# A sixth pair of weight halves from the middle of the kernel on, in a decoder layer on eight cores

**Profile.** One profiled execution on the slowest core, in us unless ns is written; L12 is line 12 of the kernel. 1 busy time (PEld: TensorE's weight loads), 2 busy tenths in 40 slices (PEclk: granted clock), 3 DMA queues, 4 the chain that ended last, 5 costly groups with the idle time before them and its releaser, 6 DMA issues.

```text
span 325.7 us, 4893 instructions; the slowest of 8 cores (316.5 to 325.7 us)
## 1 busy us (share of the span) xinstructions
PE 310.4 (95%) x1826; PEld 262.3 (81%) x1826; DVE 256.8 (79%) x376; ACT 206.5 (63%) x272; POOL 25.8 (8%) x30
## 2 busy tenths in 40 slices
PE   6999989999999999999989999999799999999991
PEld 5787889998998898978879764577688888888981
DVE  1699996467637679696778997979899898999965
ACT  3799472238816887467457325478487878877861
POOL 0000100000000000100124803400000000000002
PEclk9999999999999999999968999999799999999998
DMA  6999954219999988999942999999999999999801
GB/s 154 279 295 331 344 187 173 66 23 272 238 165 313 252 268 250 311 220 340 328 154 64 278 296 328 342 329 336 321 317 327 342 337 334 294 330 333 321 2 64
DMA packets 26834, 83.53 MB, mean 257 GB/s; under 512 B 3483, under 2 KB 6939, under 8 KB 26812
## 3 DMA queue, kind: packets, MB, share of 16 engines
q1 hardware_dynamic: 26668, 83.10, 81.8%
q10 hardware_dynamic: 144, 0.13, 0.1%
HBM read 82.14 MB, written 1.08 MB: 256 GB/s over the span
## 4 chain that ended last, share of the span: by engine, by line
PE 61%; DVE 19%; DMA 12%; issue 3%; ACT 2%; POOL 1%; SPq 1%; DVEq 0%; POOLq 0%; ACTq 0%
PE banks L511 14%; PE banks L512 14%; PE banks L513 13%; DMA w_raw<-in_w 9%; DVE w_lo L954 8%; DMA x_raw<-in_xT 3%; PE banks L505 3%; PE banks L506 3%; PE banks L504 3%; DVE sqacc L991 2%; DVE features L1005 2%; PE banks L785 1%; PE banks L867 1%; PE banks L657 1%; PE banks L658 1%
## 5 line engine op out<-in xcount | busy, mean ns | idle before, releaser
L954 DVE TENSOR_TENSOR w_lo<-w_raw,w_hi 128x1024 fp32r<-128x1024 f32 x104 | 126.6, 1249 | 21.8 <-ACT w_hi L1405 21.4
L1405 ACT ACTIVATE w_hi<-w_raw 128x1024 fp32r<-128x1024 f32 x104 | 108.1, 1059 | 50.0 <-PE banks L513 21.6
L511 PE MATMUL banks<-w_hi,features 128*128 128x512 f32 (+1 forms) x296 | 107.8, 364 | 2.2 <-DVE features L1332 1.9
L512 PE MATMUL banks<-w_lo,features 128*128 128x512 f32 (+1 forms) x296 | 104.8, 354 | 0.0
L513 PE MATMUL banks<-w_hi,features 128*128 128x512 f32 (+1 forms) x296 | 104.4, 353 | 0.0
L511 PEld LDWEIGHTS banks<-w_hi,features 128*128 128x128 f32 x296 | 56.1, 190 | 13.0 <-DVE features L1332 2.3
L513 PEld LDWEIGHTS banks<-w_hi,features 128*128 128x128 f32 x296 | 56.1, 189 | 8.1
L512 PEld LDWEIGHTS banks<-w_lo,features 128*128 128x128 f32 x296 | 56.1, 190 | 7.5 <-issue 0.7
L1405 ACT ACTIVATE w_hi<-w_more 128x1024 fp32r<-128x1024 f32 x18 | 18.8, 1059 | 8.8 <-DMA w_more<-in_w 6.1
L504 PE MATMUL banks<-features,w_hi 128*128 128x320 f32 (+2 forms) x80 | 24.4, 305 | 0.0
L505 PE MATMUL banks<-features,w_lo 128*128 128x320 f32 (+2 forms) x80 | 24.3, 304 | 0.0
(11 more groups left out here) (233 smaller groups left out, 435.4 us busy)
## 6 DMA issues: line engine op xcount, KB each, us to landing
w_raw<-in_w SPq DMA_DIRECT2D x109, 512.0 KB, 10.2
w_more<-in_w SPq DMA_DIRECT2D x19, 512.0 KB, 10.4
x_raw<-in_xT SPq DMA_DIRECT2D x7, 512.0 KB, 10.8
tail<-in_w SPq DMA_DIRECT2D x6, 512.0 KB, 10.4
rs_b<-in_w SPq DMA_DIRECT2D x6, 512.0 KB, 10.8
w_raw<-in_w SPq DMA_DIRECT2D x7, 128.0 KB, 9.3
x_raw<-in_xT SPq DMA_DIRECT2D x2, 256.0 KB, 4.8
bias<-dist_scratch_near SPq DMA_DIRECT2D x4, 128.0 KB, 6.2
```

What stands on the lines that cost most here:

```text
L511: pe.matmul(dst, act(0), w_hi[:, s, c], start=first, stop=False)
L512: pe.matmul(dst, act(0), w_lo[:, s, c], start=False, stop=False)
L954: dve.tensor_tensor(w_lo[:, s, :], raw_at(u), w_hi[:, s, :].bitcast(F32), ALU.subtract).then_inc(w_lo_done, 1)
L1405: act.activation(w_hi[:, s, :], raw_at(u), ACT.Copy).then_inc(w_hi_done, 1)
```

**Timings so far.**

| | before |
|---|---|
| median of 3 runs | 329.04 us (327.02 to 329.18) |
| the profiled execution's own time, and the span of its slowest core (2) | 327.47 us, 325.7 us |
| spans of cores 0 to 7 | 321.9, 318.5, 325.7, 317.4, 318.3, 321.3, 316.5, 320.4 us |
| busy on core 2: TensorE, VectorE, ScalarE, GpSimd | 310.4, 256.8, 206.5, 25.8 us |
| transfers on core 2 | 83.53 MB, mean 257 GB/s |

**Computes.**

```python
def reference(x, ...):
    h = rmsnorm(x, norm_mix_g[l])
    z = h @ w_in[l]                       # one projection: four mixers and their gates
    y_a = gmlp_spatial_gate(a_u, a_v, ...) @ w_a_out[l]
    y_b = (b_b * causal_short_conv(b_c * b_x, b_conv[l])) @ w_b_out[l]
    y_c = dilated_mixture(c_q, c_k, c_v, rel_bias) @ w_c_out[l]   # groups 0, 1, 2 of attention
    y_d = multiscale_pool(d_z, d_w[l], d_scale[l]) @ w_d_out[l]
    g = jax.nn.sigmoid(gates).reshape(B, S, N_BRANCH, D_MODEL)
    merged = g[:, :, 0] * y_a + g[:, :, 1] * y_b + g[:, :, 2] * y_c + g[:, :, 3] * y_d
    x = x + merged @ w_o[l]
    h2 = rmsnorm(x, norm_ff_g[l])
    x = x + jnp.square(jax.nn.relu(h2 @ w_ff1[l])) @ w_ff2[l]     # 4096 wide
    return rmsnorm(x, final_g)
```

**Change tried.** From the unit behind PV2 on (PV2 is the product of attention group 2), the first 2048 columns of `kv_area`, where group 2's numerators lay until then, hold a sixth pair of halves. Units before take over the slot of five units back, units behind it that of six back, and at the mark where the sixth pair enters, two units are made instead of one. What lay there later (squares for a norm, the final gain row) moves to `late`; the gain row (`gfin`) is loaded by a transfer that waits for the merged gates and stands ahead of unit E_0.0, not at PV2. The residual's second half is split ahead of the refill of mark F_0.1 on both engines.

```diff
+SIXTH = ORDER[U["G2_1", 0]] + SLOTS + 1
+def slot_freed(i):
+    return i - SLOTS if i < SIXTH else None if i == SIXTH else i - SLOTS - 1
...
+SLOT = dict(zip(SPLIT, split_slots()))
+REFILLS = {i: [j for j in range(SLOTS, len(SPLIT)) if slot_freed(j) == i or (j == SIXTH and slot_freed(j - 1) == i)] for i in range(len(SPLIT))}
...
+            ... ("w_sixth", 0, [P, 2, UNIT], F32R))
...
-        sq_out, gfin_b, x2, x3, x_own, x3g = part(0), part(2), part(4), part(6), part(8), part(14)
+        x2, x3, x_own, x3g = part(4), part(6), part(8), part(14)
+        sq_out, gfin_b = ((lambda c, i=i: late[:, i + c.start // HALF, c.start % HALF:c.start % HALF + c.stop - c.start]) for i in (4, 6))
...
+        def hi_at(u):
+            return w_hi[:, SLOT[u], :] if SLOT[u] < SLOTS else w_sixth[:, 0, :]
+        def lo_at(u):
+            return w_lo[:, SLOT[u], :] if SLOT[u] < SLOTS else w_sixth[:, 1, :]
...
             reached(sp, "PV2")
             sp.dma_start(x_own, x_own_in).then_inc(tail_in, 16)
-            sp.dma_start(gfin_b, gfin.partition_broadcast(P)).then_inc(tail_in, 16)
-            raws(U["G2_1", 0] + SLOTS + RAW_SLOTS, N_UNITS)
+            raws(U["G2_1", 0] + SLOTS + RAW_SLOTS, U["E_0", 0])
+            sp.wait_ge(half_merged, 4)
+            sp.dma_start(late[:, 6:8, 0:HALF], gfin.partition_broadcast(P).rearrange("p (a b) -> p a b", a=2)).then_inc(gfin_in, 16)
+            raws(U["E_0", 0], N_UNITS)
...
             def refill(*marks_):
                 for m in marks_:
                     for u, freed_by in enumerate(FREED_BY):
-                        if freed_by == m and u in ORDER and ORDER[u] + SLOTS < len(SPLIT):
-                            low(SPLIT[ORDER[u] + SLOTS])
+                        if freed_by == m and u in ORDER:
+                            for i in REFILLS[ORDER[u]]:
+                                low(SPLIT[i])
...
                 if kind == "X":
                     residual_low(1)
+                    refill("F_0.1")
...
                 else:
                     refill(marks_[0])
+                    if step == ("F", 0, 0):
+                        continue
```

More of the change, by code:

```diff
@@ L137, with split_slots @@
 ORDER = {u: i for i, u in enumerate(SPLIT)}
+SIXTH = ORDER[U["G2_1", 0]] + SLOTS + 1
+def slot_freed(i):
+    return i - SLOTS if i < SIXTH else None if i == SIXTH else i - SLOTS - 1
+def split_slots():
+    slots = []
+    for i in range(len(SPLIT)):
+        slots.append(i % SLOTS if i < SLOTS else SLOTS if slot_freed(i) is None else slots[slot_freed(i)])
+    return slots
+SLOT = dict(zip(SPLIT, split_slots()))
+REFILLS = {i: [j for j in range(SLOTS, len(SPLIT)) if slot_freed(j) == i or (j == SIXTH and slot_freed(j - 1) == i)] for i in range(len(SPLIT))}
 GROWN, MORE = U["G3_1", 2], 5
@@ L190, in build @@
         feat, late = area("feat_area", 2 * KT * COLS, ("features", 0, [P, 2, KT, COLS], F32R), ("late", 0, [P, 2 * KT, COLS], F32))
-        x_sb, qk, p2, pt2, kT1, kT0, rel_wide, v2, v1, v0, o2, v2T, tail = area(
+        x_sb, qk, p2, pt2, kT1, kT0, rel_wide, v2, v1, v0, o2, v2T, tail, w_sixth = area(
             "kv_area", 8192, ("x_raw", 0, [P, KT, WIN], F32), ("qk", 0, [P, 2, 2, 4, P], F32R), ("p2", 0, [P, 4, FAR], F32),
@@ L196, in build @@
             ("kT0", 3328, [P, 2, K0_TOKENS], F32), ("rel_wide", 3840, [BUCKETS + 1, 2, 3 * HEADS, ROWS], F32R), ("v2", 3840, [P, 8, WIDTH], F32), ("v1", 5888, [P, 5, WIDTH], F32),
-            ("v0", 7168, [P, 2, WIDTH], F32), ("o2", 7680, [P, WIDTH], F32), ("v2T", 5888, [P, 2, WIN], F32), ("tail", 0, [P, 8192], F32))
+            ("v0", 7168, [P, 2, WIDTH], F32), ("o2", 7680, [P, WIDTH], F32), ("v2T", 5888, [P, 2, WIN], F32), ("tail", 0, [P, 8192], F32), ("w_sixth", 0, [P, 2, UNIT], F32R))
         squares, diag, dist_sb, onehot_sb, onehot_r, bias, bias2, v1T, w_more = area(
@@ L278, in build @@
         head_hi, head_lo = sem("head_hi"), sem("head_lo")
-        tab_in, ident_in, onehot_in, pen_in, mix_in, tail_in = sem("tab_in"), sem("ident_in"), sem("onehot_in"), sem("pen_in"), sem("mix_in"), sem("tail_in")
+        tab_in, ident_in, onehot_in, pen_in, mix_in, tail_in, gfin_in = sem("tab_in"), sem("ident_in"), sem("onehot_in"), sem("pen_in"), sem("mix_in"), sem("tail_in"), sem("gfin_in")
         consts_set, dw_zero, ws_masked = sem("consts_set"), sem("dw_zero"), sem("ws_masked")
@@ L304, in build @@
         dve_step, act_step, pool_step = sem("dve_step"), sem("act_step"), sem("pool_step")
-        MIX_DMAS, TAIL_DMAS = 6, 2
+        MIX_DMAS = 6
         def residue(ap, r, first=0, last=BLOCKS):
@@ L471, in _ @@
                 pool.tensor_tensor(merged[n], merged[n], gate_at(b, n), ALU.add).then_inc(half_merged, 1)
+            pool.wait_ge(gfin_in, 16)
             for n, (c, _) in enumerate(FINAL):
                 pool.wait_ge(x3_set, n + 1)
-                pool.tensor_tensor(x3g[:, c], x3[:, c], gfin_b[:, c], ALU.mult).then_inc(x3g_set, 1)
+                pool.tensor_tensor(x3g[:, c], x3[:, c], gfin_b(c), ALU.mult).then_inc(x3g_set, 1)
         @block.tensor
@@ L501, in by_weights @@
             def by_weights(dst, u, c, toks, k):
[L503 to L506, removed]
+                hi, lo = hi_at(u)[:, c], lo_at(u)[:, c]
+                pe.matmul(dst, hi, feat[:, 0, k, toks], start=k == 0, stop=False)
+                pe.matmul(dst, lo, feat[:, 0, k, toks], start=False, stop=False)
+                return pe.matmul(dst, hi, feat[:, 1, k, toks], start=False, stop=k == KT - 1)
             def by_acts(dst, u, c, act, first, last):
[L510 to L513, removed]
+                hi, lo = hi_at(u)[:, c], lo_at(u)[:, c]
+                pe.matmul(dst, act(0), hi, start=first, stop=False)
+                pe.matmul(dst, act(0), lo, start=False, stop=False)
+                return pe.matmul(dst, act(1), hi, start=False, stop=last)
             pe.wait_ge(consts_set, 1)
@@ L619, in taken_back @@
                 for blk in range(2):
-                    s = ORDER[U["K2", blk]] % SLOTS
+                    hi, lo = (at(U["K2", blk])[:, tile_cols(k)] for at in (hi_at, lo_at))
                     d = dst[:, blk * WIDTH:(blk + 1) * WIDTH]
                     q = lambda part_: q2[:, part_, blk].rearrange("p r a i -> p (r a i)")
-                    pe.matmul(d, w_hi[:, s, tile_cols(k)], q(0), start=True, stop=False)
-                    pe.matmul(d, w_lo[:, s, tile_cols(k)], q(0), start=False, stop=False)
-                    mm = pe.matmul(d, w_hi[:, s, tile_cols(k)], q(1), start=False, stop=True)
+                    pe.matmul(d, hi, q(0), start=True, stop=False)
+                    pe.matmul(d, lo, q(0), start=False, stop=False)
+                    mm = pe.matmul(d, hi, q(1), start=False, stop=True)
                 done(mm, f"QK_{k}")
@@ L784, in near_unit @@
                         c = tile_cols(k)
-                        pe.matmul(both, w_hi[:, ORDER[u] % SLOTS, c], feat[:, :, k, toks], start=k == 0, stop=False)
-                        mm = pe.matmul(dst[:, 0:n], w_lo[:, ORDER[u] % SLOTS, c], feat[:, 0, k, toks], start=False, stop=k == KT - 1)
+                        pe.matmul(both, hi_at(u)[:, c], feat[:, :, k, toks], start=k == 0, stop=False)
+                        mm = pe.matmul(dst[:, 0:n], lo_at(u)[:, c], feat[:, 0, k, toks], start=False, stop=k == KT - 1)
                     done(mm, mark)
@@ L952, in low @@
                 dve.wait_ge(w_hi_done, ORDER[u] - HEAD_UNITS + 1)
-                s = ORDER[u] % SLOTS
-                dve.tensor_tensor(w_lo[:, s, :], raw_at(u), w_hi[:, s, :].bitcast(F32), ALU.subtract).then_inc(w_lo_done, 1)
+                dve.tensor_tensor(lo_at(u), raw_at(u), hi_at(u).bitcast(F32), ALU.subtract).then_inc(w_lo_done, 1)
             def refill(*marks_):
@@ L1317, in _ @@
             refill(*parts("wo_00", 2))
-            dve.wait_ge(tail_in, 16 * TAIL_DMAS)
+            dve.wait_ge(tail_in, 16)
             def residual(n):
@@ L1379, in mean_square @@
                 dve.wait_ge(x3_set, n + 1)
-                return dve.tensor_tensor_reduce(out=sq_out[:, c], in0=x3[:, c], in1=x3[:, c], scale=1.0 / D, scalar=start,
+                return dve.tensor_tensor_reduce(out=sq_out(c), in0=x3[:, c], in1=x3[:, c], scale=1.0 / D, scalar=start,
                                                 op0=ALU.mult, op1=ALU.add, accum_out=res)
@@ L1399, in high @@
             def high(u):
-                s = ORDER[u] % SLOTS
                 act.wait_ge(w_in[PLACE[u]], 16 * TURN[u])
-                if ORDER[u] >= SLOTS:
-                    reached(act, FREED_BY[SPLIT[ORDER[u] - SLOTS]])
-                act.activation(w_hi[:, s, :], raw_at(u), ACT.Copy).then_inc(w_hi_done, 1)
+                if ORDER[u] == SIXTH:
+                    reached(act, "PV2")
+                elif ORDER[u] >= SLOTS:
+                    reached(act, FREED_BY[SPLIT[slot_freed(ORDER[u])]])
+                act.activation(hi_at(u), raw_at(u), ACT.Copy).then_inc(w_hi_done, 1)
             def refill(*marks_):
```

(11 more changed lines are left out.)

**Predicted.** TensorE was taken to set the pace, busy for all 63 us from 237 to 300 us. Gains of 1.2 us for sure and about 1 us for slow cores gave 329.0 - 2.2 = 326.8 us, range 323.5 to 329.6.

**Effect.** The kernel now needs 1.1% more time.

The change makes the kernel slower by about 1%: a median of 329.59 us (21 runs) against 327.02 us (21 runs) of the kernel before, run beside it. The ratio is 1.0106, with a 95% interval of 1.0074 to 1.0137. Some executions of a kernel are slow, most of them with a lower granted clock on one die; the ratios here leave these out, the medians don't. In the profiled executions the mean of the eight cores' spans goes from 320.0 to 322.3 us, and the slowest core's span from 325.7 to 327.3 us.

A forecast was written before the change was run, and what follows sets the result against it.

The forecast's parts named there:

- TensorE sets the pace of the feed-forward part: From 237 to 300 us TensorE is busy for all 63 us at full clock, so a sixth pair gains nothing there.
- The wait for the residual's second half shrinks from 1.9 to some 0.7 us: Between 217.79 and 229.11 us VectorE makes one low less, so the residual's part starts about 1.2 us sooner.
- the 1.2 us of the sum: The gain counted as sure, from TensorE's shorter stall for the residual's second half, kept by all cores.
- The credit to the sixth pair: Ahead of the residual, the sixth pair was to have one low made long before; the new order puts one low behind.
- A place of the ring freed one low half sooner: Between 160 and 180 us later units move forward by about 1 us, a less sure gain for cores awaiting branch A.
- The gain row is covered by the lead of the ring: In the full stretch the gain row costs a unit's worth of transfer, which the ring's lead should cover.
- The way to the other side: Ahead of the attention scores the extra unit stalls TensorE 2 to 3 us, giving 331 us; slower by over 1%: 0.09.

**Why the prediction was wrong.**

**The main cause of the measured time.** With six pairs ScalarE rounds the first unit of the output projection one refill earlier, ahead of the copy of branch D. That unit had not landed: ScalarE stood 6.6 to 10.8 us for it, and TensorE 1.0 to 3.8 us for branch D on six of eight cores. With that one refill moved behind the copy, six pairs kept, the kernel took 1.0018 of the time before in place of 1.0106, and no core waited for branch D; with the refill moved ahead of the copy in the kernel before, with five pairs, it took 1.0221. The 1.06% are a net figure: the new order alone gains 0.7%, so the sixth pair and its late gain row lose 1.7% beside it, and the one refill is half of that.

The forecast was 326.8 us, 2.2 us below the 329.0 us that three runs of the kernel before had given; 21 runs give 327.02. The measured 329.59 us lies just inside the stated range, 323.5 to 329.6 us, but only by luck: the starting point was 2 us too high. The difference was forecast as a gain of 2.2 us and is a loss of 1.06%, some 3.5 us.

The mean over the eight cores of the first start of three rows of TensorE, and of the span, in the profiled executions, in us:

| | before | after | third refill behind D | new order alone | before, refill ahead of D |
|---|---|---|---|---|---|
| product that makes branch D's input | 185.8 | 186.8 | 186.9 | 186.0 | 186.3 |
| transposes of branches A and C | 191.7 | 195.4 | 192.8 | 191.9 | 200.1 |
| start of the last transposes | 301.8 | 303.1 | 301.1 | 300.3 | 308.6 |
| span | 320.0 | 322.3 | 320.5 | 318.6 | 326.9 |

Between the first two rows the kernel before needs 5.9 us, the changed one 8.6, the one with the refill moved back 5.9 again, and the one with the refill ahead of D 13.8. The first row holds scatter from ahead of the change as well: 0.4 us of its difference between before and after are there already at the product of attention group 2 (135.5 and 135.9 us), where both kernels still run alike.

**The steps, one by one.**

- *TensorE sets the pace of the feed-forward part, and a sixth pair has nothing to take away there.* Right: with the pair entering only at the output projection, new order and late gain row kept, the kernel took 1.0004 of before, and with the same two parts and five pairs 0.9971.
- *The wait for the residual's second half shrinks from 1.9 to some 0.7 us.* The direction was right, to 1.0 us with the whole change. The new order alone gives the 0.7 us and the 1.2 us of the sum, and 0.9932 of the time. The credit to the sixth pair was wrong: with six pairs and the old order the wait was 2.2 us. VectorE makes one low half per refill mark whatever the number of pairs, so only the order takes one out of the stretch in front of the residual. Two terms were left out. A wait of 0.5 us for a square follows in every kernel with the new order. And behind the old wait the clock fell to 0.50 for some 3.4 us on three of the eight cores, which cost each of them some 1.5 us; with the new order no core lost it there.
- *A place of the ring freed one low half sooner brings later units forward by about 1 us, and the wait for branch A of slow cores goes.* This is the step that failed. TensorE's wait for branch A is indeed gone (2.3 and 2.5 us on two cores before, none after), but the same shift was not followed through ScalarE's program: what it asks for moved forward by a whole refill, ahead of branch D, and the transfer by less. In the mean over the cores ScalarE began to wait for the first unit of the output projection at 180.5 us in place of 187.2, and began to round it at 189.3 in place of 192.5. A wait of 5.3 us behind the copy of D became one of 8.8 us in front of it. The sum took 1 us off for this, and the stretch from the product for D to the transposes alone measured 2.6 us more.
- *The gain row is covered by the lead of the ring.* Five pairs with the late gain row and the new order took 0.9971 (0.9941 to 1.0001), and the new order alone, on another chip, 0.9932 (0.9893 to 0.9971). At the end of the kernel no cost was seen on seven of eight cores; whether the gain row costs something stays open.
- *The way to the other side: the extra unit stands ahead of the scores, 2 to 3 us.* The mechanism was the right kind, an engine that asks too early. From the first product of these scores (groups 0 and 1) to the product for D it takes 43.4 us in the mean in all three traces with five pairs on this chip and 44.1 to 44.8 us in the three with six: 0.6 to 1.4 us more, not 2 to 3. When the pair entered later it cost nothing there (42.8 us with it and with five pairs, on the other chip). The large instance was one stage further on.

**What it cost beyond the wait.** On core 4 the granted clock fell to 0.50 during the wait of 3.7 us, and the products behind it ran at that level. The four products of branch D took 3.78 us, and four of the same form ahead of the wait took 1.88:

```profile
185.50 1.88 PE L848 MATMUL banks<-w_raw,tap_out 128*128 128x512 f32 x4
195.47 3.78 PE L848 MATMUL banks<-w_raw,branch_d 128*128 128x512 f32 x4 [3.69 <-ACT branch_d L1589]
```

That is 1.9 us more on a core that had lost 3.7. The transfers lost as well: from 170 to 212 us SyncE waited 26.1 us in all for TensorE to release places of the ring that hold the branches' output matrices (17.5 us on this core before), and the share of the transfers on core 4 fell to 0.15 from 196 to 200 us, where before it lay at 0.89 or more from 184 to 204 us.

**What stays open.** With the refill moved back, six pairs still took 1.0018, and the new order alone with five took 0.9932. So beside five pairs with the new order, the sixth pair and its late gain row cost 1.7%, and the refill moved back returns 0.9%, about half. Of the 1.9 us between the mean spans of these two runs, 0.9 us are there by branch D, and about 1.1 us come behind the start of the last transposes: from the end of those transposes to the last product it takes 11.3 to 13.3 us with six pairs and 11.0 with five. On the core with 13.3 us ScalarE waited 1.2 us for a transfer at 298 us, VectorE's low half and the step in front of the next square came later by it, TensorE then waited 1.3 us for that square, and its clock was 0.75 from 305 to 309 us. That is a similar pattern, read from the trace and not isolated by a run. The sixth pair alone doesn't account for it either: with six pairs, the late gain row and the old order that stretch took 11.0 us on five cores and 11.3 to 11.8 on three. One refill explains four fifths of the loss beside the kernel before; the other half of what the sixth pair costs beside the new order is argued.

By the Trainium skill (PSUM — Partial Sum Buffer, section Engine vs sequencer instructions) the queues of ScalarE, VectorE and GpSimd are strictly first in, first out. The trace agrees: in 10.78 us of waiting no later instruction of ScalarE ran, though the input of one had been written.

**What to carry to other kernels.**

One more buffer does not only give slack: where refills stand at fixed marks of an in-order engine, it moves each request one unit forward, and each has to be checked against the landing time of the unit it now names, and against what stands behind it in that engine's queue. Look for the refills that already wait for a transfer (here 4.55 us on a core of the kernel before); these may not move ahead of anything that the critical engine needs. If a change has two parts, time each alone: here a reordering worth 0.7% was hidden behind a buffer that, with the gain row moved for it, cost 1.7%.

**What the runs showed of the hardware.**

- With a wait of 3.7 us on core 4 and of 3.8 us on core 0 the clock fell to the lower of TensorE's two levels (1.2 GHz in place of 2.4): the granted clock was 0.50 from 196 to 200 us on core 4 and from 192 to 196 us on core 0. On core 2, with a wait of 2.7 us in the same stage, it stayed at 1.00 from 186 to 212 us. The length of a wait alone did not decide it: with six pairs and the old order waits of 1.9 and 2.3 us for branch D went with 0.50, and behind the residual's wait of 1.8 to 2.2 us in the old order the clock fell on 12 of 24 cores of three traces. Behind the 0.7 or 1.0 us of the new order it fell on none of 40 cores of five traces. A matmul of 512 columns started every 0.43 us at the lower level and every 0.23 us at the full one. The Trainium skill (TensorE: Matmul & The Clock Gate, section Wait — 56ns, not 53.3ns?) gives 426.7 and 215.7 ns for back-to-back matmuls of that size; the first agrees, the second is below the 0.23 us seen here.
- Which core is the slowest changes from run to run of one kernel: in the 17 fast runs after the change it was each of seven cores at least once. That it is core 2 in one trace and core 4 in the other says nothing about the change.
